# Reordering the first tile's attention, the h2 norm of the W stage and one tile's tail in a hybrid decoder block

### What does this kernel compute?

```
h = rmsnorm(x, g_mix_pre)
u, q, k, v, gates = split(h @ w_in + b_in)
y_pool = multiscale_pool(u, windows 2, 4, 8, 16) @ w_pool * pool_scale
y_attn = sliding_window_attention(rope(q), rope(k), v, sinks)   # window 128, 8 q heads, 2 kv heads
merged = sigmoid(g_pool) * (y_pool @ w_branch_pool) + sigmoid(g_attn) * (y_attn @ w_branch_attn)
x  = x + rmsnorm(merged @ w_out, g_mix_post)
h2 = rmsnorm(x, g_mlp_pre)
x  = x + rmsnorm(square(relu(h2 @ w_up)) @ w_down, g_mlp_post)
```

### What does the change do?

It leaves the arithmetic alone and moves instructions within the lists. Half block 1 of tile 0 (scores, maximum, exponentials, transposes) goes from step t = -1 to the pooling input that precedes it; in step t = -1 the squares of tile 1's blocks run ahead of their norms by a step; the casts of the mixing weights start two earlier. In the W stage `mlp_norm` of block b - 2, its store and the reload behind it come first in step b. At the change from tile 6 to tile 7, `mlp_norm(6, 1)` and its store stand before `residual(6, 2)` and the store of x1, `x1_square(6, 3)` goes from step 1 to step 3, and `mlp_norm(6, 3)` from step 3 to step 4.

```diff
 sync_program
             if t == LAST:
-                store_x1(t - 1, 2)
                 store_h2(t - 1, 1)
                 load_res(t - 1, 3)
+                store_x1(t - 1, 2)
...
             for b in range(1, 4):
+                if 0 <= t < LAST - 1 and b >= 2:
+                    store_h2(t, b - 2)
+                    load_res(t, b)
                 if 0 <= t and t + 3 < NT:
                     norm_out(t + 3, b - 1)
...
                 if t == LAST:
                     store_h2(t, b - 1)
-                if 0 <= t < LAST - 1 and b >= 2:
-                    store_h2(t, b - 2)
-                if t >= 0 and t != LAST - 1 and b >= 2:
-                    load_res(t, b)
+                    if b >= 2:
+                        load_res(t, b)
 tensor_program
         qk_transposes(0, 2)
-        for c in range(4):
-            pool_in(0, c)
+        prob_transposes(0, 0)
+        scores(0, 2)
+        pool_in(0, 0)
+        pool_in(0, 1)
+        values(0, 0)
+        pool_in(0, 2)
+        pool_in(0, 3)
         qk_transposes(0, 3)
...
-                if t < 0 and fo > 0:
+                if t < 0 and fo > 1:
                     prob_transposes(0, fo - 1)
...
-                if a < NT and fo > 0:
+                if a < NT and fo > (1 if t < 0 else 0):
                     values(a, fo - 1)
 scalar_program
         qk_evict(0, 2)
+        exps(0, 1)
+        pre_square(1, 1)
...
                 if fo == 1 and t > 0:
-                    if t == LAST:
-                        x1_square(t - 1, 2)
+                    x1_square(t - 1, 3 if t < LAST else 2)
+                if fo == 3 and t == LAST:
                     x1_square(t - 1, 3)
...
-                if t < 0 and fo > 0:
+                if t < 0 and fo > 1:
                     exps(0, fo)
...
-                if t < 0 and fo in EARLY_NORMS:
-                    pre_square(*EARLY_NORMS[fo])
+                if t < 0 and fo in SQUARES_1:
+                    pre_square(*SQUARES_1[fo])
 vector_program
         qkv(0, 3)
+        score_max(0, 1)
+        prob_parts(0, 0)
         norm(1, 0)
+        denominators(0, 1)
...
-                if a < NT and (t >= 0 or fo > 0):
+                if a < NT and (t >= 0 or fo > 1):
                     score_max(a, fo)
...
                 if fo == 0 and t == LAST:
+                    mlp_norm(t - 1, 1)
                     residual(t - 1, 2)
-                    mlp_norm(t - 1, 1)
-                if a < NT and fo > 0:
+                if a < NT and fo > (1 if t < 0 else 0):
                     prob_parts(a, fo - 1)
-                if t < 0 and fo > 0:
+                if t < 0 and fo in NORMS_1:
+                    norm(*NORMS_1[fo])
+                if t < 0 and fo > 1:
                     denominators(0, fo)
-                if t < 0 and fo in EARLY_NORMS:
-                    norm(*EARLY_NORMS[fo])
...
-                if fo == (5 if t < LAST else 3) and t > 0:
+                if fo == (5 if t < LAST else 4) and t > 0:
                     mlp_norm(t - 1, 3)
...
             for b in range(4):
+                if 0 <= t < LAST - 1 and b > 1:
+                    mlp_norm(t, b - 2)
                 if 0 <= t < NT - 3 and b >= 1:
                     norm(t + 3, b - 1)
...
                 if 0 <= t < LAST - 1 and b > 0:
                     residual(t, b - 1)
-                if 0 <= t < LAST - 1 and b > 1:
-                    mlp_norm(t, b - 2)
-    EARLY_NORMS = {0: (1, 1), 2: (1, 2), 4: (1, 3)}
+    SQUARES_1 = {1: (1, 2), 3: (1, 3)}
+    NORMS_1 = {1: (1, 1), 2: (1, 2), 4: (1, 3)}
 pool_program
         prob_norm(0, 0)
+        cast_mix(0)
         rope(0, 2)
         root(PRE, 1, 0, "presq", EPS)
         rope(0, 3)
+        prob_norm(0, 1)
+        root(PRE, 1, 1, "presq", EPS)
+        cast_mix(1)
...
-                if t < 0 and fo > 0:
+                if t < 0 and fo > 1:
                     prob_norm(a, fo)
-                if t < 0 and fo in EARLY_NORMS:
-                    root(PRE, *EARLY_NORMS[fo], "presq", EPS)
                 if t < 0 and fo % 2 == 1:
                     rope(1, fo // 2)
+                if t < 0 and fo in SQUARES_1:
+                    root(PRE, *SQUARES_1[fo], "presq", EPS)
...
-                if t < 0:
-                    cast_mix(fo)
+                if t < 0 and fo < 6:
+                    cast_mix(2 + fo)
+                if t < 0 and fo >= 6:
+                    k = (fo - 6) * 4
+                    po.dma_start(out=wout[:, k:k + 4, :], in_=w_out[:, k:k + 4, :]).then_inc(*inc("w_out", k, by=16))
...
                 if fo == 1 and t > 0:
-                    if t == LAST:
-                        root(MLP, t - 1, 2, "x1sq", EPS)
+                    root(MLP, t - 1, 3 if t < LAST else 2, "x1sq", EPS)
+                if fo == 3 and t == LAST:
                     root(MLP, t - 1, 3, "x1sq", EPS)
...
-            if t < 0:
-                for k in (0, 4):
-                    po.dma_start(out=wout[:, k:k + 4, :], in_=w_out[:, k:k + 4, :]).then_inc(*inc("w_out", k, by=16))
```

### Where does the old version spend its time?

How to read it: one execution, slowest core, us unless ns; L and a number is a source line. 1 busy time by engine, 2 the same in 40 slices (tenths; PEclk the granted TensorE clock), 3 DMA queues, 4 the chain that set the end, 5 groups by cost and what they waited for, 6 DMA issues and landing times.

```text
span 1647.2 us, 25235 instructions; the slowest of 8 cores (1635.8 to 1647.2 us)
## 1 busy us (share of the span) xinstructions
PE 1553.0 (94%) x7772; PEld 719.4 (44%) x7928; DVE 690.1 (42%) x1113; ACT 610.6 (37%) x1558; POOL 474.1 (29%) x632
## 2 busy tenths in 40 slices
PE   3579999998999999889999999999999999999998
PEld 2334444443444444334444444444444444444443
DVE  4447565757575756535304223133042141230321
ACT  3348565656565656433203113022032131230320
POOL 2545555555564645221020020110200201102001
PEclk9889999999999999999999999999999999999999
DMA  7495566766665643476512022130120120301101
GB/s 190 92 182 117 148 132 152 140 158 125 157 164 132 142 90 112 167 204 221 171 67 61 14 77 39 39 90 1 64 65 8 72 49 26 103 1 51 52 1 64
DMA packets 103010, 162.24 MB, mean 98 GB/s; under 512 B 64096, under 2 KB 64096, under 8 KB 101856
## 3 DMA queue, kind: packets, MB, share of 16 engines
q1 hardware_dynamic: 100128, 132.81, 27.2%
q0 software_dynamic: 2752, 27.79, 11.0%
HBM read 125.45 MB, written 65.01 MB: 116 GB/s over the span
## 4 chain that ended last, share of the span: by engine, by line
PE 83%; DMA 5%; issue 4%; DVE 3%; ACT 2%; SPq 2%; POOL 1%; DVEq 0%; ACTq 0%; POOLq 0%
PE ps L672 13%; PE pb L566 11%; PE pa L693 7%; PE pv L672 7%; PE pt L672 7%; PE pb L693 6%; PE pa L692 6%; PE pb L692 6%; PE pa L581 5%; DMA xres<-x 4%; PE pb L474 2%; PE pa L595 2%; PE pa L596 2%; PE ps L503 2%; PE pb L475 1%
## 5 line engine op out<-in xcount | busy, mean ns | idle before, releaser
L1121 DVE TENSOR_TENSOR act<-rl 128x512 bf16<-128x512 f32 x256 | 190.4, 748 | 220.1 <-ACT rl L860 218.9
L1150 POOL TENSOR_SCALAR stats<-stats 128x1 f32<-128x1 f32 x127 | 33.3, 262 | 812.6 <-ACT tmp L875 694.4
L566 PE MATMUL pb<-hT,wmix 128*128 128x512 bf16 x989 | 239.2, 383 | 9.0 <-ACT gt L732 4.5
L672 PE MATMUL ps<-h2T,wup 128*128 128x512 bf16 x1005 | 230.1, 379 | 1.0
L693 PE MATMUL pa<-wdn,act 128*128 128x512 bf16 x512 | 194.0, 379 | 1.1
L692 PE MATMUL pa<-wdn,act 128*128 128x512 bf16 x491 | 186.1, 379 | 0.0
L693 PE MATMUL pb<-wdn,act 128*128 128x512 bf16 x480 | 181.9, 379 | 0.9
L692 PE MATMUL pb<-wdn,act 128*128 128x512 bf16 x462 | 175.1, 379 | 0.0
L672 PEld LDWEIGHTS ps<-h2T,wup 128*128 128x128 bf16 x1024 | 100.2, 98 | 120.8
L566 PEld LDWEIGHTS pb<-hT,wmix 128*128 128x128 bf16 x1024 | 93.7, 98 | 114.4 <-issue 22.1
L1209 POOL TENSOR_TENSOR merged<-gt 128x512 bf16<-128x512 f32 x64 | 82.7, 1292 | 211.6 <-DVE gt L947 205.6
(11 more groups left out here) (167 smaller groups left out, 2237.3 us busy)
## 6 DMA issues: line engine op xcount, KB each, us to landing
xres<-x SPq DMA_DIRECT2D x36, 512.0 KB, 5.6
x_d<-xres SPq DMA_DIRECT2D x32, 512.0 KB, 3.1
xb<-x_d SPq DMA_DIRECT2D x32, 512.0 KB, 3.2
y<-xb SPq DMA_DIRECT2D x31, 512.0 KB, 2.6
xin<-x SPq DMA_DIRECT2D x28, 512.0 KB, 5.2
h_d<-h2b SPq DMA_DIRECT2D x32, 256.0 KB, 3.5
s_wup<-w_up POOLq DMA_DIRECT2D x16, 512.0 KB, 10.1
s_wdn<-w_down POOLq DMA_DIRECT2D x16, 512.0 KB, 7.9
```

Source lines behind the costliest of these rows:

```text
L566: m = pe.matmul(bank[2 + i], lhsT=wmix[:, fo, c0:c0 + 128], rhs=hT[:, t % 3, k, :], start=k == 0, stop=k == 7)
L672: m = pe.matmul(bank[4 + j % 4], lhsT=wup[:, j, k, :], rhs=h2T[:, t % 2, k, :], start=k == 0, stop=k == 7)
L1121: ve.tensor_tensor(out=act[:, j, :], in0=r, in1=r, op=ALU.mult).then_inc(*inc("act", t, j))
```

### How fast was the old version?

| | us |
|---|---|
| median of 3 runs | 1648.35 |
| the profiled execution | 1648.32 |
| its slowest core, first to last instruction | 1647.2 (the cores: 1635.8 to 1647.2) |
| PE / DVE / ACT / POOL busy in it | 1553.0 / 690.1 / 610.6 / 474.1 |

### Did it help?

New time over old: 0.9939, so faster.

The changed kernel takes 1639.63 us (median of its runs, 1638.46 the fastest); before it took 1648.35 us. Runs with all cores undisturbed give a ratio of 0.9939, 95% interval 0.9912 to 0.9967: about 9 us less, where 21 were forecast.

The account below looks back on a forecast made before the run. TensorE, busy 94% of the span, was taken as the bound, so the change could win only where it waits. The sum was 1648 - 10 - 7 - 4 = 1627 us, with 1613 to 1643 us in 8 of 10 cases.

Parts of the forecast that it names:

- the term of 10 us for tile 0's attention: Step t = -1: half block 1 beside the pooling input's matmuls and earlier squares were to save about 10 us.
- Two idle times of VectorE of 2.9 us before two norms: Tile 0's attention: VectorE's waits of 2.87 and 2.88 us before two norms were to go, squares being taken earlier.
- 5 us for half block 1 out of the step: Tile 0's attention: 5 us of a half block's 6.7 counted, since half block 2 still needs tile 1's first qkv.
- The term of 7 us for h2 first in the W stage: End of each W stage: six boundaries at 2.5 us are 15, half counted because some wait stays: 7 us.
- The first half of the mechanism: W stage: h2 first sends store and reload some microseconds sooner; the residual had waited 3.03 us for its reload.
- strongest way to the other side: W stage: h2 at the step's head holds back PSUM evictions, 35 us if unhidden, ending about 1670 us; no separate chance.
- The term of 4 us for tile 6's tail: Tile 6's tail: last reload about 3 us sooner, the residual's 3.21 and TensorE's 2.63 us waits go; 4 us together.
- the stretch of 16 matmuls in 5.30 us: Tile 6's tail: 16 matmuls at 5.30 us instead of 3.61 were to go, within the 4 us estimated there.

### Why was the prediction wrong?

The kernel took 9 us less (ratio 0.9939, interval 0.9912 to 0.9967), and 21 were forecast as the sum of three terms: 10 for tile 0's attention, 7 for the W stages, 4 for tile 6's tail. The direction and the places were right. The main cause of the measured outcome: the forecast took idle time of other engines, and TensorE's waits at one change of tiles on the slowest core, for time that TensorE would win everywhere. Once an idle time was gone, another instruction in VectorE's list, or what GpSimd made from it, held TensorE up, so that the first two parts won 2.4 and 2.3 us on the mean core instead of 10 and 7. The third won 3.0, and with 0.5 us lost in tile 6 that is 7.1 in all. The first term fell 7.6 us short, the second 4.7.

**The step that failed: the term of 10 us for tile 0's attention.** It measured 2.4 us (the first gate of tile 0 starts at 117.1 us before, at 114.7 after). It was made of two numbers, and both were read from VectorE, not from what TensorE waited for. TensorE's own waits between 55 and 113 us fell only from 22.5 to 19.4 us on the slowest core.

- *Two idle times of VectorE of 2.9 us before two norms* were counted as gain. They went (2.88 us became 0.39), and were worth 0.3 to 0.6 us: with the squares and norms alone put back, the first gate came at 115.3 us, against 114.7 to 115.0 in the executions that keep them early. In the trace of before, the transposes of half block 4 started at 86.03 us, ahead of the norm at 86.34, and waited for an eviction by ScalarE that stood behind the norm's square. Moving the square freed that eviction, but the norm now stands ahead of the half block's reciprocal on VectorE, and the transposes wait 3.16 us for the normalisation that needs it. The idle time was not on the path of TensorE, and so was no term of the sum.
- *5 us for half block 1 out of the step.* The prediction said that half block 2 still needs the first qkv of tile 1. It doesn't need its data: its scores were made at 46 to 49 us, and its maximum stood behind that qkv's additions in VectorE's list, which waited for TensorE. So the step began 1.6 us earlier (this maximum at 65.9 instead of 67.5 us), not 5. With the maximum, exponentials and normalisation of half block 2 put ahead of that qkv, the maximum started at 51.2 us and the first gate came 3.0 us earlier. That it is 3 and not 15 shows that the start of half block 2 does not set the pace of the rest of the step; two half blocks and one qkv of tile 1 took about 13 us both before and after, and which of them sets this isn't shown. Half block 1 and the earlier casts of the weights were not put back by themselves, so the 1.8 to 2.1 us that the squares leave of the 2.4 are theirs together.

**The term of 7 us for h2 first in the W stage** measured 2.3: over tiles 0 to 5, 508.7 us before, 506.4 after, and 508.4 with h2 put back at the end of the step. The first mistake was in its size: two waits of TensorE for a branch at the start of tile 1, 2.5 us on the slowest core, were taken for all six changes of tiles, 15 us, and halved. Before the change these waits came to 4.5 us over all six on that core, and to 2.2 on the mean core. They didn't go either: afterwards they are 3.8 to 3.9 us on every core. The first half of the mechanism was right: the residual's wait for its reload went, and with it waits inside the gate stages (for the attention's exponentials, transposed probabilities and their normalisation: 9.6 us over tiles 1 to 5 on the slowest core before, 1.1 after), so that the gate stages of tiles 1 to 4 fell by 1.5 to 3 us each. But the W stages gave 1.5 us back. The prediction's strongest way to the other side, h2 at the head of the step holding back the evictions of PSUM, did happen, at this small price: `post_gain`, which frees the banks of mix_out, came behind h2 and a norm, and TensorE waited 0.8 us in mix_out and 0.7 us at the next tile's first branch. That the late `post_gain` alone cost this, as I first thought, was too narrow: put ahead of h2, it removed the first wait and lengthened the second to 1.6 us, with next to no change of the tile period (83.6 us against 83.7). Only with the last norm of the stage also moved behind the last `post_gain` did both go: tile 0 took 85.5 us instead of 87.9, tiles 1 to 5 414.8 instead of 418.5, and the kernel 1634.12 us (ratio 0.9909, interval 0.9873 to 0.9944). So what held this part down lay in VectorE's order, and the mean core won 6.8 us by changing it.

**The term of 4 us for tile 6's tail** measured 3.0 (47.3 to 44.3 us from tile 7's first gate to the MLP) and was about right. With the old order alone put back, tile 7's gate stage took 39.7 us instead of 36.2. One of two waits for a gate stayed, 2.9 us on the slowest core, as the residual of block 2 still waits for its own reload; and the stretch of 16 matmuls in 5.30 us, which the prediction counted as won, is on that core still there, now behind this wait. It is there on two of the eight cores, where it was on four before.

**What the sum left out.** The time is that of the slowest core. Before, the mean tile period over tiles 1 to 5 differed from core to core, 83.8 to 85.2 us; after, it was 83.7 us on all eight. With h2 put back at the end of the step the periods differed again (84.0 to 84.8 us). The differences go with the residual's waits for its reload: over these tiles they come to 7.7 us on the quickest core before and to 19.5 on the slowest, and to nothing after. In the profiled executions the spread of the cores' ends fell from 11.4 to 5.9 us, so the slowest core won 9.9 us where the mean won 7.1. Part of this is chance, as other runs before spread by 6.2 to 12.4 us.

Left open: what paces tile 0's attention now; what stopped one core for 4.5 us in one execution (no releaser in the trace), and the 7.5 us that another waited once for a transposed load.

### What carries over to other kernels?

Count an engine's idle time as a gain only after finding which instruction of the bottleneck waits for the one behind it; a wait of the bottleneck itself, with what released it, is the row to start from. After taking a wait away, look along the same list for the next instruction that will hold up the same consumer: two waits in a row on one chain are one loss, and here removing the first alone won nothing. Sum a wait over all the places where it is to go, and over the cores, before multiplying one place by their number. Where a transfer stands on every tile's path, taking it off can also bring the cores together, and then the slowest core gains more than the mean.

### What did the runs show of the hardware?

In step t = -1 the 16 matmuls of one qkv took 4.8 us (84.5 to 89.3 us on core 1 after the change; granted clock 0.57 in that stretch, so mostly the lower of the two levels, 1.2 GHz), where TensorE had just stood idle for 3.16 us and run only a few short instructions since; from 58.7 to 61.5 us, with a granted clock of 1.00, the same 16 took 2.8 us. The change did not alter this: on the eight cores the three qkv of that step took 2.8 to 5.3 us before and 4.0 to 5.0 after.

At the start of tile 7 the 16 matmuls of a gate took 3.61 us at a granted clock of 1.00 and 5.30 us at 0.68. The second happened on core 6 before (709.42 us, behind an idle time of 2.63 us) and on core 3 after (694.51 us, behind 2.94 us). An order of instructions that leaves TensorE one such wait can cost the wait and 1.7 us behind it.

A norm of VectorE took 1.28 us elsewhere and 2.01 us at 82.60 us on core 3, where a 1.04 us addition on GpSimd had started at 82.47. The Trainium skill, page "SBUF — State Buffer", section "Who interferes with whom", says that a VectorE instruction with two inputs in SBUF contends with a GpSimd instruction that reads SBUF, and that the port pair the two share is an exclusive lock. The trace agrees: the norm took longer by 0.73 us, most of the 0.91 us that the addition still ran. Here it delayed the reciprocal that the transposes waited for.
